# A hybrid decoder layer with gathered experts: five of 32 dot products computed by GpSimd and ScalarE

## The diff under test

Five dots, of the tiles 5, 6, 11, 12 and 17 of 32, leave VectorE: GpSimd multiplies the row tile in place by a copy of x in SBUF, and ScalarE sums it. ScalarE makes the copy of x once, from PSUM. GpSimd's products stand in its program among the gathers: two before the gather of (g=1, k=5), two before that of (1, 9), one before the gathers of expert_v. VectorE's remaining dots write their product over the row tile, and no longer wait for an earlier dot.

```diff
+BY_POOL = (5, 6, 11, 12, TOPK + 1)
...
-        products = [xnT[:, i * UC:(i + 1) * UC, :].rearrange("p k t -> p (k t)") for i in range(2)]
+        x_spread_sb = xnT[:, 0:UC, :].rearrange("p k t -> p (k t)")
...
             m = before - WEIGHT_TILES
-            if m < 2 * TOPK:
-                eng.wait_ge(dotted, m + 1)
+            if m in BY_POOL:
+                eng.wait_ge(summed_by_act, BY_POOL.index(m) + 1)
+            elif m < 2 * TOPK:
+                eng.wait_ge(dotted, dve_dots(m + 1))
...
+                def multiply(i):
+
+                    pool.wait_ge(x_spread, 1)
+                    wait_landed(pool, u_tile(0, BY_POOL[i]))
+                    u = ring[:, slot(u_tile(0, BY_POOL[i])), :]
+                    nc.gpsimd.tensor_tensor(u, u, x_spread_sb, ALU.mult).then_inc(multiplied, 1)
+
                 for g in range(2):
                     for k in range(TOPK):
                         if k % HALF == 0:
                             pool.wait_ge(idx_ready, 2 * g + k // HALF + 1)
                         n = u_tile(g, k)
+                        if g == 1 and k == 5:
+                            multiply(0)
+                            multiply(1)
+                        if g == 1 and k == 9:
+                            multiply(2)
+                            multiply(3)
                         free_slot(pool, n)
...
+                multiply(4)
                 for g in range(2):
                     pool.wait_ge(v_idx_ready, g + 1)
...
+                def sum_product(i):
+
+                    act.wait_ge(multiplied, i + 1)
+                    u = ring[:, slot(u_tile(0, BY_POOL[i])), :]
+                    nc.scalar.activation(u, u, ACT.Copy, accum_out=all_dots[:, BY_POOL[i]:BY_POOL[i] + 1])\
+                        .then_inc(summed_by_act, 1)
...
+                    if g == 0:
+                        act.wait_ge(rep_done, 1)
+                        nc.scalar.activation(x_spread_sb, x_rep, ACT.Copy).then_inc(x_spread, 1)
                 copy_names(1)
                 routes(0)
+                sum_product(0)
+                sum_product(1)
+                sum_product(2)
                 routes(1)
+                sum_product(3)
                 for g in range(2):
-                    act.wait_ge(dotted, TOPK * (g + 1))
+                    act.wait_ge(dotted, dve_dots(TOPK * (g + 1)))
+                    act.wait_ge(summed_by_act, 4 + g)
                     nc.scalar.activation(acts[:, g, :], dots[:, g, :], ACT.Gelu).then_inc(acts_ready, 1)
+                    if g == 0:
+                        sum_product(4)
...
                 def dot(g, k):
+                    if TOPK * g + k in BY_POOL:
+                        return
                     n = u_tile(g, k)
-                    done = TOPK * g + k
-                    if done >= 2:
-                        dve.wait_ge(dotted, done - 1)
                     wait_landed(dve, n)
                     u = ring[:, slot(n), :]
-                    nc.vector.scalar_tensor_tensor(out=products[k % 2], in0=u, scalar=1.0, in1=x_rep, op0=ALU.mult, op1=ALU.mult,
+                    nc.vector.scalar_tensor_tensor(out=u, in0=u, scalar=1.0, in1=x_rep, op0=ALU.mult, op1=ALU.mult,
                                                    accum_out=dots[:, g, k:k + 1]).then_inc(dotted, 1)
...
-                dve.wait_ge(rep_done, 1)
+                dve.wait_ge(x_spread, 1)
                 for k in range(3):
                     dot(0, k)
```

More of the change, by code:

```diff
@@ L137, in hybrid_layer @@
         gate, dots, acts = pairs(TOPK), pairs(TOPK), pairs(TOPK)
+        all_dots = dots.rearrange("p g k -> p (g k)")
         total = after_window(2)
@@ L171, in hybrid_layer @@
         constants, own_taken, own_copied = sem("constants"), sem("own_taken"), sem("own_copied")
+        x_spread, multiplied, summed_by_act = sem("x_spread"), sem("multiplied"), sem("summed_by_act")
         gains_spread, gains_copied = sem("gains_spread"), sem("gains_copied")
@@ L227, in last_of, with dve_dots @@
             return FIRST[name] + dict(MATRICES)[name]
+        def dve_dots(m):
+            return m - sum(1 for k in BY_POOL if k < m)
         def free_slot(eng, n):
```

## What the kernel has to compute

```python
x = x + concat(conv_group, mlstm_group) @ w_out          # the mixer
xn2 = rmsnorm(x, norm_ffn_g)
x = x + peer_ffn(xn2, ...)                               # below
return rmsnorm(x, norm_final_g)

def peer_ffn(xn, w_query, sub_keys_1, sub_keys_2, expert_u, expert_v):
    ...                                                  # idx, gate: 16 of 16384 experts
                                                         # for each token and each of 8 heads
    u = jnp.take(expert_u, ib, axis=0)                   # rows of 2048 float32
    act = jax.nn.gelu(jnp.einsum('td,thkd->thk', xb, u), approximate=False)
    vv = jnp.take(expert_v, ib, axis=0)
    return jnp.einsum('thk,thkd->td', gb * act, vv)
```

## Where the time went without the edit

| | before |
|---|---|
| time, median of 3 runs | 467.08 us (467.05 to 467.97) |
| the profiled execution: its own time | 468.35 us |
| span of its slowest core, core 4 | 466.8 us (cores: 463.0 to 466.8) |
| busy in the span: TensorE, VectorE, ScalarE, GpSimd | 61%, 32%, 12%, 14% |
| moved by DMA | 151.93 MB, mean 325 GB/s |
| chain that ended last: DMA, SyncE's queue, VectorE, TensorE | 33%, 29%, 14%, 8% |

### Profiler output for the unedited kernel

The page is one execution under the profiler, slowest core; times in us unless marked ns, Lnnn a source line. Parts: engine busy times, 40 slices in busy tenths (PEclk is TensorE's granted clock), DMA queues, the critical chain, the costliest instruction groups (busy, mean ns, idle before and its releaser), DMA issues.

```text
span 466.8 us, 4794 instructions; the slowest of 8 cores (463.0 to 466.8 us)
## 1 busy us (share of the span) xinstructions
PE 286.6 (61%) x1726; PEld 118.5 (25%) x1726; DVE 151.2 (32%) x313; ACT 57.4 (12%) x98; POOL 67.4 (14%) x75
## 2 busy tenths in 40 slices
PE   0499879756956565666647664373500497659665
PEld 0296245212722122101013221162200132022001
DVE  0323111000401000000020073478999999930001
ACT  2421210000001000200000001023305132001000
POOL 2100000000000000000000013224322334467100
PEclk9999889999965556555557555576555667759766
DMA  7999999999999999999999999999999999999981
GB/s 214 331 338 338 343 331 346 342 324 345 333 343 345 343 341 332 331 345 346 339 338 340 336 331 343 340 336 340 339 342 332 333 345 334 327 287 343 341 306 36
DMA packets 22639, 151.93 MB, mean 325 GB/s; under 512 B 3792, under 2 KB 4048, under 8 KB 4180
## 3 DMA queue, kind: packets, MB, share of 16 engines
q1 hardware_dynamic: 13104, 94.51, 59.9%
q0 software_dynamic: 9216, 56.67, 35.8%
q10 hardware_dynamic: 296, 0.45, 0.3%
HBM read 161.80 MB, written 0.26 MB: 347 GB/s over the span
## 4 chain that ended last, share of the span: by engine, by line
DMA 33%; SPq 29%; issue 14%; DVE 14%; PE 8%; ACT 1%; DVEq 1%; POOL 0%; POOLq 0%; ACTq 0%
SPq L252 28%; DMA ring<-weights 24%; DMA ring<-expert_v,v_idx 6%; DVE xnT L876 4%; DMA ring<-expert_u,idx 4%; DVE x_nat L884 3%; PE ps L532 3%; PE ps L393 2%; PE ps L502 1%; PE ps L315 1%; PE ps L480 1%; DVE x_nat L811 0%; PE ps L372 0%; PE ps L441 0%; DVE x_nat L823 0%
## 5 line engine op out<-in xcount | busy, mean ns | idle before, releaser
L315 PE MATMUL ps<-ring,xnT 128*32 128x256 f32 (+1 forms) x512 | 67.1, 553 | 30.9 <-DMA ring<-weights 30.9
L876 DVE SCALAR_TENSOR_TENSOR xnT<-ring,ps 128x2048 f32<-128x2048 f32 x32 | 71.4, 2284 | 9.0 <-DMA ring<-expert_u,idx 9.0
L287 POOL DMA_INDIRECT ring<-expert_u,idx x32 | 30.3, 946 | 216.8 <-DVE idx L840 154.1
L532 PE MATMUL ps<-ring,x_nat 128*32 128x512 f32 x256 | 40.7, 762 | 13.3 <-DMA ring<-expert_v,v_idx 13.3
L315 PEld LDWEIGHTS ps<-ring,xnT 128*32 128x32 f32 (+1 forms) x512 | 23.8, 139 | 73.9 <-issue 71.2
L441 PE MATMUL ps<-ring,mixT 128*32 128x512 f32 x128 | 31.0, 1057 | 17.7 <-DMA ring<-weights 16.9
L315 PE MATMUL ps<-ring,work 128*32 128x256 f32 x256 | 25.5, 550 | 20.5 <-DMA ring<-weights 20.5
L296 POOL DMA_INDIRECT ring<-expert_v,v_idx x32 | 31.8, 993 | 30.3 <-DVE xnT L876 22.4
L510 PE MATMUL ps<-work,rows 128*128 128x512 f32 x8 | 6.1, 932 | 22.3 <-DVE x_nat L920 22.3
L315 PEld LDWEIGHTS ps<-ring,work 128*32 128x32 f32 x256 | 9.9, 143 | 36.0 <-issue 34.3
L532 PEld LDWEIGHTS ps<-ring,x_nat 128*32 128x32 f32 x256 | 7.7, 121 | 44.6 <-issue 44.5
(11 more groups left out here) (221 smaller groups left out, 279.8 us busy)
## 6 DMA issues: line engine op xcount, KB each, us to landing
ring<-weights SPq DMA_DIRECT2D x88, 1024.0 KB, 33.7
x_nat<-x_window SPq DMA_DIRECT2D x2, 1024.0 KB, 10.2
ring<-expert_u,idx POOLq DMA_INDIRECT x32, 16.3
ring<-expert_v,v_idx POOLq DMA_INDIRECT x32, 14.0
smalls<-small ACTq DMA_DIRECT2D x1, 297.5 KB, 8.9
out<-work SPq DMA_DIRECT2D x1, 128.0 KB, 1.7
out<-work ACTq DMA_DIRECT2D x1, 128.0 KB, 1.8
sxT<-gains ACTq DMA_DIRECT2D x1, 18.0 KB
```

Of the source, the lines that this page charges most:

```text
L287: pool.indirect_dma_start(ring[:, slot(n), :], None, expert_u, bass.IndirectOffsetOnAxis(ap=idx[:, g, k:k + 1], axis=0))\
L315: last = nc.tensor.matmul(ps[g * rows_of:(g + 1) * rows_of, bank, 0:width], lhs(k, g), w[:, kk * 1024 + g * width:kk * 1024 + (g + 1) * wi ...
L532: last = nc.tensor.matmul(ps[b * OWN:(b + 1) * OWN, 4, :], spread[:, g, k, :], v[:, b * BLOCK:(b + 1) * BLOCK], start=False, stop=g == 1 a ...
L876: nc.vector.scalar_tensor_tensor(out=products[k % 2], in0=u, scalar=1.0, in1=x_rep, op0=ALU.mult, op1=ALU.mult, accum_out=dots[:, g, k:k + ...
```

## Expected

The prediction took the stream of gathered rows, not VectorE, to bound the kernel where the change acts. 467.1 us less 2.3 us for the filled dip, and a little for smaller dips, gave 464.6 us, range 462.8 to 467.0 us.

## On the chip

Change in run time: +0.77%.

The changed kernel took 471.37 us (median of 9 runs, 469.91 to 473.01), the kernel before 467.83 us beside it (9 runs, 467.05 to 468.31): a ratio of 1.0077, 95% interval 1.0058 to 1.0097. It is slower by about 3.5 us.

What follows compares the result with a forecast made beforehand.

Steps and rivals of the forecast that it cites:

- The dots pace VectorE: Before both `weigh` calls: five of 32 dots leave VectorE, so the first comes about 8 us earlier, the second about 10.
- A product takes about 4 us: GpSimd's products, estimated at 4 us each; gathers behind the first two are issued at about 337 to 342 us.
- the wait of 8.79 us: GpSimd's wait for a dot in the kernel before, given as the reason the first two products' delay of gathers is harmless.
- The tiles already queued: While GpSimd runs the first two products, row tiles already queued for transfer last to about 350 us.
- The dip around the second `weigh`: Transfers behind 405 us fall to 308, 259 and 302 GB/s; against 340 GB/s 2.3 us are lost, and should be filled.
- the forecast 0.5%: Whole kernel: the gain expected from filling the dip, from 467.1 us to a likeliest 464.6 us.
- The strongest way to the other side: GpSimd products of about 10 us hold gathers back some 20 us per pair; time near 475 us; chance of slower 0.10.

## Afterwards

### Why the prediction was wrong

The main cause of the slowdown: while GpSimd multiplies, VectorE's small SBUF-to-SBUF instructions stand still until the product is over; the dots behind them come late, and the gathers that need their slots with them. In the changed kernel three instructions of 16 elements took 7.25, 6.09 and 4.41 us instead of about 0.2 us, some 17.2 us in all, more than the 11 us that five dots of 2.2 us give back.

Point by point:

- *The dots pace VectorE, so five fewer bring the second `weigh` forward by 10 us.* This step failed, because its sum had no term for what GpSimd's products do to VectorE: it put it at nothing. The second Gelu, behind which the second `weigh` runs, started at 415.41 us, not near 400 us, against 410.35 us before; from the first dot, on the slowest cores, it was 126.6 us instead of 120.3 us. With the products left out and GpSimd not held in their place it was 109.4 us, against 119.4 us with all 32 dots on VectorE, written over the row tiles: the 10 us are real, and the products took them away.
- *A product takes about 4 us, and the gathers behind the first two go out at 337 to 342 us.* This held, within a microsecond: 4.51 us, and 340.20 and 342.91 us. But the first of the two had gone out at 332.14 us in the kernel before: the wait of 8.79 us into which the products were to fall lies behind it, so it was 8 us late.
- *The tiles already queued cover the time in which GpSimd multiplies.* They covered the first one (340 GB/s from 340 to 350 us). They did not cover the second: VectorE's stall of 6.09 us delayed the dot whose slot the next gather needs, the gather went out at 363.57 us instead of 356.04 us, and on the slowest core the DMA share fell to 0.48 from 360 to 370 us. From 340 to 400 us the eight cores moved 303 to 321 GB/s instead of 335 to 341. Against 340 GB/s they lack 3.4 to 6.5 us of transfers, and the kernel became 3.5 us slower.
- *The dip around the second `weigh`, where the stream falls to 259 to 308 GB/s, is 2.3 us of time.* This term failed as well. With the products left out and nothing in their place the dip filled: 328 to 336 GB/s on the eight cores from 400 to 430 us, against 310 to 330 GB/s with all 32 dots on VectorE, written over the row tiles. But that kernel took 0.9992 times the kernel before (0.9963 to 1.0020), which excludes the forecast 0.5%, though not a gain of up to 0.4%. The 2.3 us were those of one core: from 400 to 430 us the eight cores of the kernel before lacked 1.0 to 2.8 us against 340 GB/s, and core 0, which lacked most, had a span of 464.0 us, shorter than the 466.8 us of the slowest, core 4. A deficit of one core's mean GB/s was taken for time at the end.
- *The strongest way to the other side: if a product took 10 us, GpSimd's program would hold the gathers back, the queue would run dry, and the time would be 475 us.* The queue did run low, though with products of 4.5 us and through VectorE.

What separates the cause from its rivals: five products put in alone, with all 32 dots left on VectorE, made the kernel 1.0209 times as long (1.0149 to 1.0269). All 32 dots on VectorE, written over the row tiles, without products, made it 1.0019 times (0.9990 to 1.0048) on the same chip. With GpSimd held about 4 us for each product but reading nothing, it was 1.0019 times (0.9988 to 1.0050), below the whole change (1.0077, 1.0058 to 1.0097), and the stream had no hole: 330 to 335 GB/s on the eight cores from 340 to 400 us. With the products put in alone it was 296 to 313 GB/s. With all the products kept and only started under runs of dots, the kernel took 1.0031 times the kernel before (0.9999 to 1.0064), which overlaps with the change and decides nothing. So the stall of VectorE is the larger part. Two ends are open. The changed kernel was not run on the chips of these experiments, so its ratio is compared with theirs across chips. And whether GpSimd's own hold of the gathers adds a little to the time isn't settled: with the hold and without it the ratios are 1.0019 and 0.9992, and their intervals overlap. What keeps the filled dip from showing in the time is open too.

The Trainium skill, "SBUF — State Buffer", section "Who interferes with whom", states that VectorE and GpSimd share one pair of ports as an exclusive lock, and that VectorE contends when it runs in a 2-port mode or reads two inputs from SBUF. The traces agree: TENSOR_SCALAR and TENSOR_TENSOR within SBUF took up to 7.3 us instead of 0.2 us where a product was running (which mode a TENSOR_SCALAR ran in they do not show), while dots that read x from PSUM (2.28 us), FIND_INDEX8 (2.30 us) and a reduction out of PSUM (0.69 us) ran through products undisturbed.

### What to carry to other kernels

Before work goes to an idle GpSimd, list what VectorE does in that time: a tiny instruction that needs the shared way into SBUF waits for the whole product, whatever its own size. A stall of that kind looks in the profile like a long instruction, not like idle time, so compare the mean of each small group before and after. A dip in the mean bandwidth of one core is not yet time to be won: here it was filled, and the time stayed within 0.4%.

### What the runs showed of the hardware that was not expected

- Two products back to back on GpSimd held a VectorE instruction through both: it started at 332.83 us, the first product ended about 335.6 us, and it was done only at 340.08 us. Where GpSimd waited for its first product before the second (products of one buffer with itself, all 32 dots on VectorE), VectorE got in between: 0.92 us, then 0.18 us for the next instruction, then 3.39 us until the end of the second product.
- A product of a buffer with itself, written into another buffer, took 3.6 us (3.61 us for a single one, 7.40 us for two), one of two buffers, written over one of them, 4.51 us.
- GpSimd was not slowed by the VectorE instructions that waited: 8.98 and 8.96 us for a pair, 4.51 us for a single product, against 9.00 us for a pair that ran under dots.
